# Level products in two bank groups, and x asked for one chunk earlier, in a two-layer diffusion step with linear attention and a mixture of experts

## The chip, the cores and the metric

The kernel runs on one core of one Trainium2 chip. The metric is the device time of one execution in microseconds (us). The core has a matrix engine (PE, TensorE), a vector engine (DVE), a scalar engine (ACT), a general engine (POOL, GpSimd) and a sync engine (SP) that here only issues transfers. All of them run their own instruction queues and meet at semaphores.

## What is computed

Two layers, each for two streams of 128 tokens (a context stream and a denoising stream) of width 1024, in float32. Cut to what matters here:

```python
def trunk_layer(x, cvec, lw, gla_s0, k_ctx, v_ctx):
    sh1, sc1, g1, sh2, sc2, g2 = ada_mod(cvec, lw['w_ada'], lw['b_ada'])   # silu(c) @ w_ada (1024 x 6144) + b_ada
    h = rms_norm(x, lw['norm_mix']) * (1 + sc1) + sh1
    gq, gk, gv, gg, glr, conv_in, nq, nk, nv = jnp.split(h @ lw['w_in'], split_points, axis=-1)
    gla_o, gla_state = gla_mixer(...)     # gated linear attention, forward and backward in time
    conv_o = conv_module(...)             # depthwise convolution, 31 taps
    na = attend_dense(...) or neighborhood_attention(...)
    x = x + g1 * (jnp.concatenate([gla_o, conv_o, na], axis=-1) @ lw['w_out'])
    h = rms_norm(x, lw['norm_ffn']) * (1 + sc2) + sh2
    return x + g2 * moe(h, ...), ...      # 64 experts of 1024 -> 256 -> 1024, top 8, and a shared one

# inside gla_mixer, for each of 4 heads and both directions:
attn[i, j] = sum_d q[i, d] * k[j, d] * exp(bc[i, d] - bc[j, d])   for j <= i, bc the running sum of log decays
o = attn @ v + (q * exp(bc)) @ s_prev
```

## The kernel before

**The start.** The modulation product silu(c) @ w_ada is cut into 12 chunks of 512 columns, 2 MB each. Four of them (`ADA_FIRST`) are made at the very start for layer 0: SP asks for them in order into the four slots of `ring`, and for the two halves of x (512 KB each) after chunk 1. PE makes `first_product(0)` and `first_product(1)`, 64 small matmuls each, as their chunks land. Then it waits for POOL's constants (`built`), turns x with `turn_x` (32 matmuls against a diagonal matrix that holds the inverse root of the mean square), makes `first_product(2)` and `(3)`, and shows the modulation (`modulation`). ACT copies each product out of its bank (`first_kept`) and, after the first two copies, squares x (four pieces with their sums), from which DVE works out the inverse root and `diagonal`. After `modulation`, DVE makes scale and shift (`scale_shift`) and both ACT and DVE write the normalized, transposed activations `hT` (`keep_hT`). The projections (`project`) then walk over the chunks of `w_in`, each in one of three ring slots; the first, `I_CONV`, is 2176 KB, the second, `I_NAX`, 3072 KB. SP asks for chunk n of this list only when the product that used the slot before has been made (for the first three: `first_done` 1, 2, 3). Between `I_NAX` and the next chunk SP also issues some 34 small transfers (gains, gate weights, states, the router), all of which PE waits for (`small_in`, `vec_in`) ahead of two small transposes at L785.

**The level loop.** For the linear attention, the triangle j <= i is cut into 7 levels (`LEVELS`), in each of which the decay factors into a part for i and a part for j. There are 8 groups g: 2 streams, 2 pairs of heads, 2 directions (`dr`). For each group

- PE makes the exponents (`decays(g)`), two groups ahead;
- ACT takes their exponential into `E` (two buffers);
- POOL multiplies it with q and k into `X` (`decayed`, 14 products a group, 15 from group 4 on; two buffers); group 0 is made by DVE;
- PE makes the 7 level products for the two heads (`pairs(g)`), and where dr is 0 an eighth (number `LEVELS`, q times k for the diagonal);
- DVE writes the masked level products into `att` (`combine(g)`): one multiplication where dr is 0, then 7 predicated copies;
- PE multiplies `att` with v (`outputs`), behind `pairs` of every second group, and last for group 7.

PE's order in the loop is `pairs(g)`, `decays(g + 2)`, `ada_step(5 + g)` while there are chunks of w_ada left, `outputs(g - 1)` where g is even. Layer 0 makes 12 further modulation chunks (8 of its own, 4 of the next layer), the last of them at g = 6; layer 1 makes 8, the last at g = 2. ACT, behind `E` of group 4, issues four transfers of the modulation bias (`load_bias`).

Level lv of head e is put in bank `(4, 6)[e] + lv // 4`: each head has two banks, and every level of both is shown at once by one signal, `pair_shown`. DVE gives back all four banks with its last copy, by `masked`, and `pairs(g)` waits for `masked` of group g - 1 before its first matmul.

**The experts.** Behind the mixer come the output projection, the router and a planner that sorts the experts by load (`order_ready`). Three experts are loaded ahead; SP streams the other 61 (3 MB each) from `order_ready` on into five slots, each transfer as PE frees its slot. PE works through 26 passes over them.

Of the kernel before, what the change touches and what calls it, by code (L numbers as in the profile page):

```python
# [25 lines left out]
P = 128  # L26
# [27 lines left out]
EPS = 1e-6  # L54
LEVELS = 7
HALF = P // 2
NEVER = -1e30
# [57 lines left out]
def placed():  # L115
# [48 lines left out]
    pT_shown=1, pT_ready=1, pv_shown=1, cat_na=1, decay_shown=8, E_ready=8, X_ready=8, pair_shown=16,  # L164
    masked=8, o_shown=8, go_ready=2, goT_shown=2, g1_shown=2, g1_kept=4, h_shown=2, h_copied=2,
    cat_gla=2, st_pre=1, st_exp=1, kd_ready=1, st_shown=1, st_kept=1, mix_shown=4, x_mid=4, logits_shown=2,
# [23 lines left out]
def build(nc, A):  # L190
# [10 lines left out]
    def past(name):  # L201

        return PER_LAYER[name] * current[0]
# [141 lines left out]
    def bank(b, lo=0, hi=512):  # L345
        return ps[:, b, lo:hi]
# [106 lines left out]
    with nc.Block() as block:  # L453
        @block.sync
        def _(sp):
            sp.dma_start(craw[:, 0, 0, :], A["c_ctx"].rearrange("(p k) -> p k", k=KT)).then_inc(s["c_loaded"], 16)
            sp.dma_start(craw[:, 0, 1, :], A["c"][0].rearrange("(p k) -> p k", k=KT)).then_inc(s["c_loaded"], 16)
            for n in range(ADA_FIRST):
                sp.dma_start(ada_weights(n), ada_columns(0, n)).then_inc(first_in[n], 16)
                if n == 1:  # L460
                    for st, name in ((0, "x_prompt"), (1, "x_sample")):
                        sp.dma_start(x[:, st, :], A[name][0]).then_inc(s["x_loaded"], 16)
            for layer in range(DEPTH):
# [12 lines left out]
                for n in range(PRE[layer]):  # L476
# [26 lines left out]
                    if n == 1:  # L503
# [12 lines left out]
                        if layer:  # L516
                            sp.wait_ge(s["built"], layer + 1)
                        for dr in range(2):
# [160 lines left out]
        def _(pe):  # L679
            pe.wait_ge(s["c_step"], 1)  # L680

            def first_product(n):

                pe.wait_ge(first_in[n], 16)
                ada_product(ada_weights(n), bank(FIRST_BANKS[n], 0, P)).then_inc(s["first_done"], 1)

            first_product(0)
            first_product(1)
            pe.wait_ge(s["built"], 1)
            pe.wait_ge(s["const_set"], len(CONSTANTS))  # L690
            for layer in range(DEPTH):
# [43 lines left out]
                if layer == 0:  # L735
                    for st in range(STREAMS):
                        turn_x(0, st)
                    first_product(2)
                    first_product(3)
                    pe.wait_ge(s["first_kept"], ADA_FIRST)  # L740
                    modulation(0, 6)
                else:
                    modulation(0, 6)
                    for st in range(STREAMS):
                        turn_x(0, st)
# [128 lines left out]
                def pairs(g):  # L874

                    st, a, dr = g // 4, g // 2 % 2, g % 2
                    pe.wait_ge(s["X_ready"], past("X_ready") + g + 1)
                    if g:
                        pe.wait_ge(s["masked"], past("masked") + g)
                    for lv in range(LEVELS + (dr == 0)):  # L880
                        for e in range(2):
                            r = slice(DK * e, DK * (e + 1))
                            out = bank((4, 6)[e] + lv // 4, P * (lv % 4), P * (lv % 4 + 1))
                            if lv < LEVELS:
                                last = mm(out, X[r, dr, lv, :], X[r, dr, lv, :], start=True, stop=True)  # L885
                            else:
                                last = mm(out, kT[r, a, P * st:P * (st + 1)], qT[r, a, P * st:P * (st + 1)],
                                          start=True, stop=True)
                            if lv == LEVELS - (dr != 0):
                                last.then_inc(s["pair_shown"], 1)  # L890

# [6 lines left out]
                def outputs(g):  # L898
                    st, a = g // 4, g // 2 % 2
                    if a == 0:  # L900
                        if st == 0:
                            pe.wait_ge(s["cat_na"], past("cat_na") + 1)
                        else:
                            pe.wait_ge(s["ada_kept"], past("ada_kept") + ADA_MADE[layer])
                    pe.wait_ge(s["masked"], past("masked") + g + 1)
# [52 lines left out]

                pe.wait_ge(s["masked"], past("masked") + 8)
                pe.wait_ge(s["cat_conv"], past("cat_conv") + 1)  # L960
# [259 lines left out]
        def _(act):  # L1220
# [7 lines left out]
            first_kept(0)  # L1228
            first_kept(1)
            act.wait_ge(s["x_loaded"], 32)  # L1230
# [10 lines left out]
            for layer in range(DEPTH):  # L1241
# [24 lines left out]

                if layer == 0:
                    first_kept(2)
                    first_kept(3)
# [262 lines left out]
        def _(dve):  # L1532
# [15 lines left out]
            for layer in range(DEPTH):  # L1548
# [42 lines left out]
                for st in range(STREAMS):  # L1591
                    diagonal(st, numbers(N_IN, 4)[:, st:st + 1])
                scale_shift(0, 6)
                if layer == 0:
# [77 lines left out]
                def combine(g):  # L1672

                    st, a, dr = g // 4, g // 2 % 2, g % 2
                    dve.wait_ge(s["pair_shown"], past("pair_shown") + 2 * g + 2)
                    if st == 1 and dr == 0:
                        dve.wait_ge(s["o_shown"], past("o_shown") + 2 * (a + 1))

                    def shown(lv):
                        at = P * (lv % 4)  # L1680
                        return ps[:, 4 + lv // 4:8:2, at:at + P]

                    out = att[:, a, :, :]
                    if dr == 0:
                        link(tt(out, shown(LEVELS), maskf[:, LEVELS, :].unsqueeze(1).broadcast_to([P, 2, P]), ALU.mult))
                    for lv in range(LEVELS):
                        w = P >> (lv + 1)
                        out_half, shown_half = (t.rearrange("p e (b a r) -> p e b a r", a=2, r=w)[:, :, :, 1 - dr, :]
# [4 lines left out]
                            shown_half)  # L1693
                        if lv + 1 < LEVELS:
                            link(last)
                    last.then_inc(s["masked"], 1)
                    dve.wait_ge(s["masked"], past("masked") + g + 1)

# [243 lines left out]
        def _(pool):  # L1942
# [6 lines left out]
            step(nc.gpsimd.tensor_tensor(key_col[:], key_col[:], expert_no[0:EXPERTS, :], ALU.add))  # L1949

            pool.wait_ge(s["const_set"], len(CONSTANTS))
            step(nc.gpsimd.tensor_tensor(key_row[:], key_row[:], wanted[0:EXPERTS, 0:EXPERTS], ALU.add))
            keep(ident[:], ALU.not_equal, 1.0, 0, [[-1, P]], 1)
            keep(flip[:], ALU.not_equal, 1.0, -(P - 1), [[1, P]], 1)
# [133 lines left out]
```

## Time and profile before

| | us |
|---|---|
| median of 3 runs | 1444.7 |
| lowest, highest | 1443.47, 1449.15 |
| the profiled execution | 1448.68 |
| its span, from the first to the last instruction | 1447.0 |
| PE busy | 1332.1 (92% of the span) |
| DVE, ACT, POOL busy | 545.5, 380.0, 109.3 |
| read from memory | 495.15 MB, 344 GB/s over the span |

Busy time is an average over stages. The chain of work that ended last, followed back from the end, tells more: at each step it goes to what released the waiting instruction. The profiled execution lies 4 us above the median.

### The profile page before, as it was taken

What the parts mean: (1) busy time and instruction counts of PE and PEld (TensorE: products, weight loads), DVE (VectorE), ACT (ScalarE), POOL (GpSimd) and SP (SyncE); (2) the same over time, 40 slices, a digit from 0 to 9 for tenths busy, and PEclk for the clock granted to TensorE, in tenths of its full rate; (3) what the DMA queues carried; (4) which work ended last, traced back from release to release, by engine and by line L of the source; (5) the groups of instructions that cost most, each with busy time, mean ns of one, the idle gap of its engine ahead of it and who ended that gap; (6) DMA issues with size and microseconds to landing.
All of it is one profiled execution on the core that took longest, in us unless ns stands there. A gap on an engine that the chain in (4) does not pass through costs nothing.

```text
span 1447.0 us, 28695 instructions
## 1 busy us (share of the span) xinstructions
PE 1332.1 (92%) x11906; PEld 694.5 (48%) x11957; DVE 545.5 (38%) x1356; ACT 380.0 (26%) x693; POOL 109.3 (8%) x356
## 2 busy tenths in 40 slices
PE   4999999998999798998789998999999989989995
PEld 4676856443444343443356665654344434434341
DVE  3291456233333233332235536443333323323322
ACT  1414214222223122222223331332222322322220
POOL 7300800000000000000000034000000000000000
PEclk8999999999999999999999999999999999999998
DMA  9665975899999999999965774659999999999995
GB/s 351 219 220 197 387 261 203 320 390 404 421 420 421 420 420 398 421 420 412 422 217 163 269 261 140 251 196 362 419 418 420 420 420 420 420 399 420 420 411 224
DMA packets 110467, 499.19 MB, mean 345 GB/s; under 512 B 14960, under 2 KB 20988, under 8 KB 60924
## 3 DMA queue, kind: packets, MB, share of 16 engines
q1 hardware_dynamic: 109820, 496.19, 86.1%
q8 instruction: 98, 1.61, 0.4%
q0 software_dynamic: 384, 1.05, 0.2%
q14 instruction: 37, 0.30, 0.1%
q10 hardware_dynamic: 128, 0.03, 0.0%
HBM read 495.15 MB, written 2.10 MB: 344 GB/s over the span
## 4 chain that ended last, share of the span: by engine, by line
PE 79%; DMA 10%; DVE 5%; ACT 3%; issue 2%; SPq 0%; DVEq 0%; ACTq 0%
PE ps L1085 26%; PE ps L1104 11%; PE ps L1071 8%; PE ps L1111 7%; DMA ring<-in_exp_w_up 5%; PE ps L777 5%; DMA store<-in_exp_w_up 4%; PE ps L774 4%; PE ps L955 4%; PE ps L376 3%; PE ps L885 2%; DVE ring L1691 2%; PE ps L721 1%; PE ps L1138 1%; DMA ring<-in_w_ada 1%
## 5 line engine op out<-in xcount | busy, mean ns | idle before, releaser
L1085 PE MATMUL ps<-ring,h 128*32 128x512 f32 x2592 | 374.7, 625 | 43.3 <-DMA store<-in_exp_w_up 24.7
L1085 PEld LDWEIGHTS ps<-ring,h 128*32 128x32 f32 x2592 | 105.7, 115 | 248.9 <-issue 248.9
L1085 PE MATMUL ps<-store,h 128*32 128x512 f32 x736 | 195.7, 611 | 13.5 <-DMA ring<-in_exp_w_up 11.3
L1104 PE MATMUL ps<-ring,work 128*32 128x512 f32 x1296 | 191.5, 598 | 1.5 <-ACT work L1479 1.5
L1071 PEld LDWEIGHTS ps<-tm,work 128*128 128x128 bf16 x2496 | 144.4, 98 | 44.3 <-issue 43.1
L1071 PE MATMUL ps<-tm,work 128*128 128x128 bf16 x2496 | 156.9, 219 | 0.3
L1866 DVE TENSOR_TENSOR work<-work,ps 128x256 f32<-128x256 f32 x52 | 21.9, 421 | 281.3 <-ACT work L1475 281.3
L1111 PE MATMUL ps<-s,hot 128*128 128x512 bf16 x350 | 108.2, 379 | 7.9 <-issue 7.9
L1872 DVE TENSOR_SCALAR store<-ps,sm 128x512 f32<-128x512 f32 x100 | 74.8, 748 | 103.3 <-PE ps L1104 103.3
L1484 ACT CAST s<-store 128x512 bf16<-128x512 f32 x100 | 61.8, 618 | 179.3 <-DVE store L1872 179.3
L777 PE MATMUL ps<-ring,store 128*128 128x512 f32 (+1 forms) x256 | 98.6, 540 | 0.4 <-ACT work L1298 0.4
L1104 PE MATMUL ps<-work 128*32 128x512 f32 x368 | 98.9, 598 | 0.0
L1475 ACT ACTIVATE work<-ps 128x256 f32<-128x256 f32 x52 | 19.9, 383 | 289.2 <-PE ps L1085 289.2
L1879 DVE TENSOR_TENSOR Y_third<-store,s 128x512 bf16<-128x512 f32 x100 | 69.2, 692 | 51.5 <-ACT s L1489 51.5
L1879 DVE TENSOR_TENSOR store<-store,s 128x512 f32<-128x512 f32 x100 | 69.2, 692 | 50.9 <-ACT s L1484 50.9
L1085 PEld LDWEIGHTS ps<-store,h 128*32 128x32 f32 x736 | 50.0, 113 | 73.7 <-issue 73.7
L1111 PE MATMUL ps<-Y_third,hot 128*128 128x512 bf16 x200 | 75.8, 379 | 0.0
L1489 ACT CAST s<-store 128x512 bf16<-128x512 f32 x100 | 61.8, 618 | 49.6 <-DVE store L1879 49.6
L1883 DVE TENSOR_SCALAR hot<-work 128x256 bf16<-128x256 f32 x50 | 14.7, 294 | 153.7 <-ACT work L1479 153.7
L1111 PEld LDWEIGHTS ps<-s,hot 128*128 128x128 bf16 x400 | 35.0, 98 | 77.3 <-issue 41.9
L1461 ACT COPY h<-ps 128x512 f32<-128x512 f32 x104 | 60.9, 586 | 41.8 <-PE ps L1071 41.8
L1479 ACT COPY work<-ps 128x512 f32<-128x512 f32 x52 | 30.4, 585 | 151.1 <-PE ps L1098 151.1
(325 smaller groups left out, 1449.6 us busy)
## 6 DMA issues: line engine op xcount, KB each, us to landing
ring<-in_exp_w_gate SPq DMA_DIRECT2D x102, 1024.0 KB, 12.6
ring<-in_exp_w_up SPq DMA_DIRECT2D x102, 1024.0 KB, 14.7
ring<-in_exp_w_down SPq DMA_DIRECT2D x102, 1024.0 KB, 15.6
ring<-in_w_ada SPq DMA_DIRECT2D x24, 2048.0 KB, 11.9
store<-in_exp_w_gate SPq DMA_DIRECT2D x26, 1024.0 KB, 16.1
store<-in_exp_w_up SPq DMA_DIRECT2D x26, 1024.0 KB, 18.0
work<-in_exp_w_down SPq DMA_DIRECT2D x26, 1024.0 KB, 13.8
ring<-in_w_in SPq DMA_DIRECT2D x6, 2048.0 KB, 12.6
```

What stands on the lines that cost most here:

```text
L774: last = mm(ps[0:w, b, 0:STREAMS * P], wt[:, kt, :], hT[:, kt, :], start=(kt == 0), stop=(kt == KT - 1))
L777: last = mm(bank(b, 0, w), hT[:, kt, P * st:P * (st + 1)], wt[:, kt, :], start=(kt == 0), stop=(kt == KT - 1))
L955: last = mm(bank(MIX_BANKS[2 * half + st]), cat[:, kt, P * st:P * (st + 1)], w[:, kt, :], start=(kt == HEADS), stop=(kt == HEADS - 1))
L1071: last = mm(bank(X_bank, P * k, P * (k + 1)), hs[:, part, st, KT // 2 * half + k, :], onehot[:, st], start=(st == 0 and part == 0), stop=( ...
L1085: last = mm(ps[first:first + TILE, 4, :], X_e[:, b, kt, first:first + TILE], gate_up(slot, kt), start=(kt == 0), stop=(kt == KT - 1))
L1104: last = mm(ps[first:first + TILE, y_bank, :], turn[:, P * j + first:P * j + first + TILE], down(slot, j, half), start=(j == 0), stop=(j = ...
L1111: last = mm(bank(2 * st + half), hot[:, st, :], part[:, 512 * half:512 * (half + 1)], start=False, stop=False, skip_group_check=True)
L1461: return nc.scalar.copy(X_e[:, b, KT // 2 * half:KT // 2 * (half + 1), :], bank(6).rearrange("p (k n) -> p k n", n=P))
L1484: nc.scalar.copy(Y_parts[0][:, cols], Y[:, cols]).then_inc(s["Y_part"], 1)
L1489: nc.scalar.copy(Y_parts[1][:, cols], Y[:, cols]).then_inc(s["Y_part"], 1)
L1872: ts(Y[:, cols], bank(7), place_weight, None, ALU.mult).then_inc(s["Y_kept"], 1)
L1879: tt((Y, Y_third)[i][:, cols], Y[:, cols], Y_parts[i][:, cols], ALU.subtract).then_inc(s["Y_left"], 1)
```

## The change

At the start, x is asked for between chunk 0 and chunk 1. POOL builds `ident` first, as soon as its memset is done, and signals `built` there; the other constants signal `built` a second time, and PE waits for that only ahead of `modulation`, DVE ahead of `scale_shift`. ACT squares x before it copies the product of chunk 1.

In the level loop the products stand in two groups: levels 7, 0, 1, 2 of both heads in banks 4 and 5, levels 3, 4, 5, 6 in banks 6 and 7. `pairs(g)` makes the first group, signals, makes the second, signals. `combine(g)` masks the first group, gives its banks back, then waits for and masks the second. `pairs(g)` waits for the two groups of g - 1 one by one. Matmuls, masks and their numbers are the same.

```diff
+LOW = (7, 0, 1, 2)
+HIGH = (3, 4, 5, 6)
+PLACE_OF = {lv: i for i, lv in enumerate(LOW + HIGH)}
-    masked=8, ...
+    masked=16, ...
 # SP, start
             for n in range(ADA_FIRST):
                 sp.dma_start(ada_weights(n), ada_columns(0, n)).then_inc(first_in[n], 16)
-                if n == 1:
+                if n == 0:
                     for st, name in ((0, "x_prompt"), (1, "x_sample")):
                         sp.dma_start(x[:, st, :], A[name][0]).then_inc(s["x_loaded"], 16)
 # PE, start
             first_product(0)
             first_product(1)
-            pe.wait_ge(s["built"], 1)
-            pe.wait_ge(s["const_set"], len(CONSTANTS))
...
                     first_product(2)
                     first_product(3)
+                    pe.wait_ge(s["built"], 2)
+                    pe.wait_ge(s["const_set"], len(CONSTANTS))
                     pe.wait_ge(s["first_kept"], ADA_FIRST)
                     modulation(0, 6)
 # PE, pairs(g)
-                    if g:
-                        pe.wait_ge(s["masked"], past("masked") + g)
-                    for lv in range(LEVELS + (dr == 0)):
-                        for e in range(2):
-                            out = bank((4, 6)[e] + lv // 4, P * (lv % 4), P * (lv % 4 + 1))
...
+                    for half, levels in enumerate((LOW, HIGH)):
+                        if g:
+                            pe.wait_ge(s["masked"], past("masked") + 2 * (g - 1) + half + 1)
+                        for lv in levels[1:] if levels is LOW and dr else levels:
+                            for e in range(2):
+                                at = P * (PLACE_OF[lv] % 4)
+                                out = bank(4 + 2 * half + e, at, at + P)
...
+                        last.then_inc(s["pair_shown"], 1)
 # ACT, start
             first_kept(0)
-            first_kept(1)
             act.wait_ge(s["x_loaded"], 32)
...
                 if layer == 0:
+                    first_kept(1)
                     first_kept(2)
 # DVE, ahead of scale_shift(0, 6)
+                if layer == 0:
+                    dve.wait_ge(s["built"], 2)
 # DVE, combine(g)
-                    dve.wait_ge(s["pair_shown"], past("pair_shown") + 2 * g + 2)
+                    dve.wait_ge(s["pair_shown"], past("pair_shown") + 2 * g + 1)
...
                     for lv in range(LEVELS):
+                        if lv == HIGH[0]:
+                            dve.wait_ge(s["pair_shown"], past("pair_shown") + 2 * g + 2)
...
-                        if lv + 1 < LEVELS:
+                        if lv in (LOW[-1], HIGH[-1]):
+                            last.then_inc(s["masked"], 1)
+                            dve.wait_ge(s["masked"], past("masked") + 2 * g + 1 + lv // HIGH[-1])
+                        else:
                             link(last)
-                    last.then_inc(s["masked"], 1)
-                    dve.wait_ge(s["masked"], past("masked") + g + 1)
 # POOL, start
+            pool.wait_ge(s["const_set"], 2)
+            keep(ident[:], ALU.not_equal, 1.0, 0, [[-1, P]], 1)
+            steps_done(pool)
+            pool.sem_inc(s["built"], 1)
             pool.wait_ge(s["const_set"], len(CONSTANTS))
             step(nc.gpsimd.tensor_tensor(key_row[:], key_row[:], wanted[0:EXPERTS, 0:EXPERTS], ALU.add))
-            keep(ident[:], ALU.not_equal, 1.0, 0, [[-1, P]], 1)
```

## Rows read from the trace of the kernel before

**Rows 1.** The page: its span, and the chain that ended last, by engine.

```profile
span 1447.0 us, 28695 instructions
...
PE 79%; DMA 10%; DVE 5%; ACT 3%; issue 2%; SPq 0%; DVEq 0%; ACTq 0%
```

**Rows 2.** Timeline of SP's queue, 0 to 48 us: start, us, instruction and count.

```profile
1.74 1.35 SPq L459 DMA_DIRECT2D ring<-in_w_ada  x2
...
7.05 0.52 SPq L462 DMA_DIRECT2D x<-in_x_sample  x1
...
20.49 6.45 SPq L402 DMA_DIRECT2D ring<-in_w_in  x2
...
46.59 0.58 SPq L402 DMA_DIRECT2D rbias<-in_router_bias  x1
```

**Rows 3.** Transfers of chunk 0, x_sample, chunk 3, `I_CONV`: us from issue to landing, last.

```profile
ring<-in_w_ada SPq DMA_DIRECT2D x1, 2048.0 KB, 8.8
...
x<-in_x_sample SPq DMA_DIRECT2D x1, 512.0 KB, 11.5
...
ring<-in_w_ada SPq DMA_DIRECT2D x1, 2048.0 KB, 22.1
...
ring<-in_w_in SPq DMA_DIRECT2D x1, 2176.0 KB, 15.3
```

**Rows 4.** Timeline of the engines, 14 to 54 us: start, us, instructions, [idle before <-releaser].

```profile
14.33 0.27 ACT L1226 COPY store<-ps 128x128 f32<-128x128 f32 x1 [11.20 <-PE ps L376]
...
16.08 3.41 PE L376 MATMUL ps<-ring,cs 128*32 128x128 f32 x64 [1.80 <-DMA ring<-in_w_ada]
...
22.42 0.23 DVE L1589 TENSOR_TENSOR sm<-sm 128x2 f32<-128x2 f32 x1 [12.20 <-ACT store L1260]
...
26.64 6.73 PE L721 MATMUL ps<-store,x 128*128 128x128 f32 x32 [7.15 <-DVE store L1573]
...
33.30 3.70 PE L376 MATMUL ps<-ring,cs 128*32 128x128 f32 x128
...
40.18 3.09 PE L770 MATMUL ps<-store,ring 128*32 128x256 f32 x16 [1.91 <-ACT store L1252]
...
53.76 0.31 PE L785 MATMUL ps<-ident,vec 37*128 37x37 f32 x2
```

**Rows 5.** The same view at the end of the level loop of layer 0.

```profile
185.74 2.57 DVE L1691 COPY_PREDICATED ring<-maskb,ps 128x128 f32<-128x128 uint16 x7 [2.63 <-PE ps L885]
...
188.36 0.71 PE L909 MATMUL ps<-work,ring 128*128 128x128 f32 x4 [1.08 <-DVE ring L1691]
```

**Rows 6.** The same view in the level loop of layer 1.

```profile
868.63 3.60 ACTq L389 DMA_DIRECT2D store<-in_b_ada  x4
...
873.44 4.06 POOL L669 TENSOR_TENSOR store<-h,work 128x64 f32<-128x64 f32 x14 [1.45 <-ACT h L1367]
873.52 1.83 PE L885 MATMUL ps<-store 64*128 64x128 f32 x28 [1.51 <-DVE ring L1691]
...
877.45 0.47 POOL L671 TENSOR_TENSOR ring<-h,work 128x128 f32<-128x128 f32 x1
...
894.60 0.71 PE L909 MATMUL ps<-work,ring 128*128 128x128 f32 x4 [1.05 <-DVE ring L1691]
```

**Rows 7.** PE's waits for masks, layer 0, layer 1: us in total, times, longest.

```profile
PE ps L885 <- DVE ring L1691: 1.0, 2, 0.7
...
PE ps L885 <- DVE ring L1691: 6.7, 6, 1.7
```

**Rows 8.** View of line L1691, layer 0: ns of one, min/median/max.

```profile
L1691 DVE COPY_PREDICATED ring<-maskb,ps x28: 293/302/452, 153.2 to 187.9; 128x128 f32<-128x128 uint16 x28
```

**Rows 9.** Busy time by stretch: PE, PEld, DVE, ACT, POOL (instructions), granted clock, DMA share, GB/s.

```profile
28.00:30.00 2.00, 2.00 (x12) 2.00 (x11) 0.00 (x0) 0.00 (x0) 2.00 (x7) 0.50 1.05 397
...
879.46:882.87 3.41, 3.41 (x28) 2.57 (x25) 0.80 (x3) 0.00 (x0) 3.07 (x11) 0.53 0.67 268
```

**Rows 10.** The same view, for most of the expert passes of layer 0.

```profile
500.00:716.00 216.00, 198.36 (x1876) 87.08 (x1881) 70.70 (x136) 54.59 (x96) 0.00 (x0) 0.96 1.00 415
```

More of the change, by code:

```diff
@@ L164 @@
     pT_shown=1, pT_ready=1, pv_shown=1, cat_na=1, decay_shown=8, E_ready=8, X_ready=8, pair_shown=16,
-    masked=8, o_shown=8, go_ready=2, goT_shown=2, g1_shown=2, g1_kept=4, h_shown=2, h_copied=2,
+    masked=16, o_shown=8, go_ready=2, goT_shown=2, g1_shown=2, g1_kept=4, h_shown=2, h_copied=2,
     cat_gla=2, st_pre=1, st_exp=1, kd_ready=1, st_shown=1, st_kept=1, mix_shown=4, x_mid=4, logits_shown=2,
@@ L516, in _ @@
                         if layer:
-                            sp.wait_ge(s["built"], layer + 1)
+                            sp.wait_ge(s["built"], layer + 2)
                         for dr in range(2):
@@ L877, in pairs @@
                     pe.wait_ge(s["X_ready"], past("X_ready") + g + 1)
-                    if g:
-                        pe.wait_ge(s["masked"], past("masked") + g)
-                    for lv in range(LEVELS + (dr == 0)):
-                        for e in range(2):
-                            r = slice(DK * e, DK * (e + 1))
-                            out = bank((4, 6)[e] + lv // 4, P * (lv % 4), P * (lv % 4 + 1))
[L884 to L890, printed above, removed]
+                    for half, levels in enumerate((LOW, HIGH)):
[3 more added lines that the diff above has]
+                            for e in range(2):
+                                r = slice(DK * e, DK * (e + 1))
+                                at = P * (PLACE_OF[lv] % 4)
+                                out = bank(4 + 2 * half + e, at, at + P)
+                                if lv < LEVELS:
+                                    last = mm(out, X[r, dr, lv, :], X[r, dr, lv, :], start=True, stop=True)
+                                else:
+                                    last = mm(out, kT[r, a, P * st:P * (st + 1)], qT[r, a, P * st:P * (st + 1)],
+                                              start=True, stop=True)
+                        last.then_inc(s["pair_shown"], 1)
                 def prior(a, e):
@@ L904, in outputs @@
                             pe.wait_ge(s["ada_kept"], past("ada_kept") + ADA_MADE[layer])
-                    pe.wait_ge(s["masked"], past("masked") + g + 1)
+                    pe.wait_ge(s["masked"], past("masked") + 2 * (g + 1))
                     for e in range(2):
@@ L957, in mix @@
                     return last
-                pe.wait_ge(s["masked"], past("masked") + 8)
+                pe.wait_ge(s["masked"], past("masked") + 16)
                 pe.wait_ge(s["cat_conv"], past("cat_conv") + 1)
@@ L1679, in shown @@
                     def shown(lv):
-                        at = P * (lv % 4)
-                        return ps[:, 4 + lv // 4:8:2, at:at + P]
+                        half, at = PLACE_OF[lv] // 4, P * (PLACE_OF[lv] % 4)
+                        return ps[:, 4 + 2 * half:6 + 2 * half, at:at + P]
                     out = att[:, a, :, :]
@@ L1693, in combine @@
                             shown_half)
-                        if lv + 1 < LEVELS:
+                        if lv in (LOW[-1], HIGH[-1]):
+                            last.then_inc(s["masked"], 1)
+                            dve.wait_ge(s["masked"], past("masked") + 2 * g + 1 + lv // HIGH[-1])
+                        else:
                             link(last)
-                    last.then_inc(s["masked"], 1)
-                    dve.wait_ge(s["masked"], past("masked") + g + 1)
                 dve.wait_ge(s["proj_done"], past("proj_done") + len(UNITS_IN))
```

## The prediction

> **What bounds the kernel now.** I read the page first. Its chain of waits is four fifths PE and a tenth transfers [rows 1], and line by line it shows two kinds of stretch. In the expert passes the memory decides: the 16 transfer engines are busy all the time (share 1.00, 415 GB/s) while PE has gaps [rows 10]. Everything before the experts, in both layers, is PE's chain with DVE and ACT in its gaps. The expert stream starts when the planner has sorted, so time won ahead of it should reach the end in full: the stream is as long as before and starts earlier.
>
> Then the timelines of the two places that the change touches. **The start:** chunk 0 lands at 1.74 + 8.8 = 10.5 us [rows 2, 3], its product is done at 14.3 [rows 4]. Chunk 1 comes at 16.08, its product ends at 19.5 [rows 4]. Only then does ACT square x, though x_sample landed at 7.05 + 11.5 = 18.55 [rows 2, 3]; the squares end with DVE's start at 22.42, and 4.2 us later, at 26.64, PE turns x [rows 4]. PE stood idle for 7.15 us. From there PE, ACT and DVE hand over directly until the projections (L770 at 40.18) and PE has no gap worth the name to L785 at 53.76 [rows 4]. **The level loop:** PE waits for masks 1.0 us in layer 0, where the modulation products fill the time that DVE masks, and 6.7 us in layer 1, where they run out after group 2 [rows 7]. In both layers the last group stands alone: PE, then 2.57 us of masks, then `outputs` [rows 5, 6].
>
> **The start, step by step.** Same bytes, other order, on a queue that is served in order. x_sample takes the place behind chunk 0: two halves of x took 18.55 - 16.08 = 2.5 us behind chunk 1, so it lands at about 13.1, and chunk 1 where x_sample landed, at 18.55.
>
> - ACT: copy of product 0 until 14.6, squares at once. They took 22.42 - 19.5 - 0.27 = 2.65 us [rows 4], so DVE starts at 17.3 and the diagonal is ready for PE at 17.3 + 4.2 = 21.5. `built` is no wait: POOL's `ident` needs two memsets, a few us into the run.
> - PE: product 1 from 18.55 for 3.41 us [rows 4], to 22.0. This now decides, not DVE. `turn_x` starts at 22.0 instead of 26.64 and takes up to 6.73 us, to 28.7. In the rows the granted clock was 0.50 there, the lower of the two levels (1.2 of 2.4 GHz) [rows 9]; PE had been idle before it. After the change it comes straight out of a product and may get the high level sooner.
> - Products 2 and 3 took 3.70 us together [rows 4], to 32.4. If `turn_x` is faster, chunk 3 decides: issued at about 8.2, landed 22.1 us later at 30.3 [rows 2, 3], product done at 32.2. Either way 32.3 instead of 37.0: a gain of 4.7.
> - Late next is the weight chunk of the first projection: 20.49 + 15.3 = 35.8 [rows 2, 3], and its bytes are not moved. L770 wanted to start at 40.18 - 4.7 = 35.5. It starts at 35.9: gain 4.3.
> - Then the small transfers. SP issues the last of them, the router's bias, at 46.59 [rows 2], behind a backlog that the change doesn't shorten. No row shows when it landed: after 46.59 + 0.58 = 47.2, and before 53.76, when PE found it there [rows 2, 4]. PE will ask at 53.76 - 4.3 = 49.5. Little is queued ahead of it by then, so I put it nearer the first, at 49 to 50: up to 0.5 us may be lost (more is rival 1). A second product at the low clock ahead of the projections could cost some tenths more, while L770 itself may run shorter, since `hT` is further along when its weights come.
>
> I take 4.2 for the start, bounds 3.6 and 4.7. All later stages of layer 0 are triggered from PE's products, transfers too, and move along. ACT's later copy of product 1 costs nothing: it is hidden in `turn_x`.
>
> **The level loop, step by step.** The number of matmuls, masks and copies is the same. New are one wait and one signal per group on PE and DVE; they fall where DVE had to wait for its own copy anyway. Banks are now given back in halves. DVE's copies are 0.30 us each, the two finest 0.45 [rows 8]: the second group (levels 3 to 6) is 1.6 us of the 2.57, so `pairs` of the next group can start 1.6 us sooner, and DVE itself starts some 1.0 us sooner, after half of a 1.83 us group.
>
> - Layer 0: both waits (1.0 us) go. Late next is PE itself, which has no other gap in the loop. At the end, DVE has masked the first group of group 7 while PE makes the second; behind the last product there remain 1.6 us instead of 2.6. Gain 1.0 + 0.9 = 1.9. Bounds 1.6 and 2.0. The chunks of w_ada landed ahead of their use and are asked for as PE frees slots, so they move along.
> - Layer 1: if nothing else came late, 6.7 + 0.9 = 7.6 would go. But POOL is next. From group 5 on it needs 4.06 + 0.47 = 4.5 us for each X [rows 6]. X of group 5 started at 873.44, behind ACT, which issues four bias transfers for 3.60 us to 872.23 [rows 6]; these start when the last modulation product is copied, and that comes 1.0 us earlier, as in layer 0. So X(5) starts at 872.4, and three of them back to back end at 885.9. `pairs(7)` follows, 1.83 us to 887.9, then 1.6 us of masks and the handovers: `outputs(7)` at 889.75 instead of 894.60 [rows 6]. Gain 4.85. In the rows a stretch of this loop (879.46 to 882.87) ran at a granted clock of 0.53 [rows 9], after PE had waited much of the time before it. With this stretch again, the exponents of group 7 come late and about 1.2 us is given back: 3.6. Nothing tells which, so I take 4.2.
>
> **The sum.** 4.2 + 1.9 + 4.2 = 10.3 us. The profiled execution's span of 1447.0 becomes 1436.7, its 1448.68 becomes 1438.4; it lies 4 us above the median, so from 1444.7 I forecast 1434.4, which is 0.7% less. About 0.5% (7.2 us) is what a measurement of this kernel can tell from no change.
>
> **Rivals.**
>
> 1. *The start gains little, because the small transfers are late next.* SP asks for the second projection chunk only after product 1, now at 22.0 instead of 19.5. If the 34 small issues behind it move by these 2.5 us, instead of being hidden by the backlog, PE waits at L785 and the start gives 4.2 - 2.5 = 1.7: total 7.8, 1436.9 us. Against it: the issue of the two chunks took 6.45 us from 20.49 on [rows 2], so the queue was full to 26.9 anyway. Chance 0.13.
> 2. *The level loop hardly shortens in layer 1,* since a chain from POOL to ACT to PE was already equally late, hidden behind the mask wait in the profile. Then layer 1 gives only the 0.9 at the end: 4.2 + 1.9 + 0.9 = 7.0, 1437.7 us. For it: X(4) to X(7) follow ACT with little room. Chance 0.13.
> 3. *What is won is lost in the experts.* The stream's length depends on when slots come free and on clock stretches in PE's waits; an earlier start may just lengthen PE's waits for it. If half is lost: 5 us, 1439.7. Against it: the stream has no trigger that isn't itself moved. Chance 0.11.
> 4. *Slower: DVE and POOL exclude each other.* Once DVE masks a first group while POOL multiplies, each POOL product would wait for a DVE copy. If POOL's 4.5 us and DVE's 3.0 add up, a group takes 7.5 us instead of about 5.5, twelve groups (2 to 7, both layers) cost 24 us, and less 4.2 the kernel is 20 us slower, 1465. It decides from the point where a group of X takes over 5.5 us with its copies. Against it: POOL's 14 products took 4.06 us beside copies too [rows 6]. Chance 0.03.
>
> Beside rival 4 stands a rule of the Trainium skill, "SBUF — State Buffer", section "SBUF: two separate sides": a port pair is shared between DVE and GpSimd as an exclusive lock, which a DVE operation with two SBUF inputs takes against a GpSimd operation that reads SBUF. By that rule the predicated copies, which read a mask in SBUF but their data in PSUM, would not lock; were they to count, the sum would be rival 4's. The trace agrees with the first reading. As to the clock, "TensorE: Matmul & The Clock Gate", section "What's actually happening", says that the throttled state is the default and activity releases it; the 0.50 behind PE's 7.15 us pause agrees, and by it `turn_x` could only be shorter than in my sum, which chunk 3 then hides.
>
> **How the numbers follow.** Forecast 0.60, rivals 0.13, 0.13, 0.11, 0.03. The likeliest case spans 9.1 to 11.6 us by its bounds; with rivals 1 to 3 and a run-to-run spread of 1 to 2 us the range is 1431 to 1441. Faster by over 0.5%: nearly all of the forecast and half of rival 1, 0.67; within 0.5%: 0.30; slower 0.03.
>
> **What the profile after would show.** `turn_x` at 22.0; L770 at 35.9 with PE waiting for the `in_w_in` transfer; L785 at 49.5 and, if late, a wait for a small transfer. In the loop of layer 0 no mask wait ahead of `pairs` and its `outputs(7)` 6.1 us earlier than before; in layer 1 waits of PE for POOL instead of DVE, X from group 5 back to back, `outputs(7)` 10.3 earlier. POOL's group at 4.5 us. The expert stage as long as before, to 1 us. I am wrong if the start moves by less than 3.6, if DVE's copies or POOL's products grow beside each other, or if the expert stage takes up what was won.

## The result and the profile after

The changed kernel took 1442.0 us (median of 20 executions, 1437.4 to 1445.2), the kernel before, run beside it, 1444.6 (20 executions). The ratio is 0.9978, with a 95% interval of 0.9969 to 0.9987: 3.2 us are gone by the ratio (1.9 to 4.5; the two medians lie 2.5 apart), where 10.3 were forecast. The interval does not reach 1, so there is a gain, but it is a third of the forecast. The time lies 1 us outside the stated range, on its slow side.

The two profiled executions would mislead here. The one of before took 1448.68 us, 4 over its median; the one of after took 1440.59, 1.4 under its own. They lie 8.1 us apart, two and a half times what the timed executions say. So the stages below are read from several executions.

The page after: its span, and the chain that ended last, by engine (rows of before in [rows 1]).

```profile
span 1438.9 us, 28713 instructions
...
PE 77%; DMA 12%; DVE 3%; ACT 3%; SPq 2%; issue 2%; POOL 1%; ACTq 0%; DVEq 0%
```

DVE has lost two hundredths of the chain; its masks, 2% of it before, are no longer in the list. DMA has won two and SP's queue, which had none, also has two. Something that a transfer and SP's issues decide is new on the chain. The timeline of the start in the profile after shows where (start, us, instructions, idle time before and its releaser), against [rows 4]:

```profile
14.36 0.63 ACT L1263 ACTIVATE store<-x 128x512 f32<-128x512 f32 x1
...
17.04 0.20 DVE L1593 TENSOR_TENSOR sm<-sm 128x2 f32<-128x2 f32 x1 [6.82 <-ACT store L1263]
...
18.38 3.23 PE L379 MATMUL ps<-ring,cs 128*32 128x128 f32 x64 [4.24 <-DMA ring<-in_w_ada]
...
21.54 3.84 PE L722 MATMUL ps<-store,x 128*128 128x128 f32 x32
...
30.58 3.02 PE L379 MATMUL ps<-ring,cs 128*32 128x128 f32 x64 [3.31 <-DMA ring<-in_w_ada]
...
37.51 3.22 PE L773 MATMUL ps<-store,ring 128*32 128x256 f32 x16 [1.93 <-ACT store L1255]
...
46.99 0.58 SPq L405 DMA_DIRECT2D rbias<-in_router_bias  x1
...
52.26 0.31 PE L788 MATMUL ps<-ident,vec 37*128 37x37 f32 x2 [0.56 <-DMA rbias<-in_router_bias]
```

`turn_x` begins 5.1 us sooner, behind product 1 without a gap. Chunk 3 makes PE wait 3.31 us, the first projection starts 2.7 us sooner than in [rows 4], and the small transposes (now L788) only 1.5. They are behind the last small transfer, the router's bias, which SP issued at 46.99 and which landed 5.2 us later. Here PE waited only 0.56 us for it. In the third profile of the same kernel it waited 4.38, and lost more behind that; this is its timeline, and two stretches of it by busy time (PE, PEld, DVE, ACT, POOL, granted clock as a share of the full 2.4 GHz, DMA share, GB/s):

```profile
53.29 0.43 PE L788 MATMUL ps<-ident,vec 37*128 37x37 f32 x2 [4.38 <-DMA rbias<-in_router_bias]
53.65 5.98 PE L777 MATMUL ps<-store,ring 128*128 128x256 f32 x16
```

```profile
51.00:52.00 1.00, 0.00 (x0) 0.00 (x0) 0.00 (x0) 0.00 (x0) 0.00 (x0) 0.71 0.81 261
...
52.00:54.00 2.00, 0.71 (x3) 0.64 (x4) 0.00 (x0) 0.22 (x1) 0.00 (x0) 0.50 0.97 344
```

PE went idle at 48.91; the clock fell within the wait, in the stretch from 51 to 52, and the last 16 matmuls of the first projection, which begin at 0.50, took 5.98 us. In the profile after, which waited 0.56 us, the same 16 took 3.72:

```profile
52.50 3.72 PE L777 MATMUL ps<-store,ring 128*128 128x256 f32 x16
```

The level loop went as forecast. Its end in layer 0 and its second half in layer 1, against [rows 5] and [rows 6]:

```profile
185.03 0.71 PE L913 MATMUL ps<-work,ring 128*128 128x128 f32 x4 [0.19 <-DVE ring L1699]
...
862.06 3.64 ACTq L392 DMA_DIRECT2D store<-in_b_ada  x4
...
866.91 4.04 POOL L672 TENSOR_TENSOR store<-h,work 128x64 f32<-128x64 f32 x14 [1.50 <-ACT h L1371]
870.90 0.45 POOL L674 TENSOR_TENSOR ring<-h,work 128x128 f32<-128x128 f32 x1
871.32 4.04 POOL L672 TENSOR_TENSOR store<-h,work 128x64 f32<-128x64 f32 x14
871.41 3.23 PE L890 MATMUL ps<-store 64*128 64x128 f32 x28 [2.05 <-POOL ring L674]
...
885.32 0.71 PE L913 MATMUL ps<-work,ring 128*128 128x128 f32 x4 [0.18 <-DVE ring L1699]
```

And PE's waits in the two loops, against [rows 7] (us in total, times, longest; the first line stands in the views of both layers, the second in that of layer 1):

```profile
PE ps L913 <- DVE ring L1699: 0.2, 1, 0.2
...
PE ps L890 <- POOL ring L674: 4.2, 2, 2.1
```

No wait for masks is left ahead of `pairs` in either layer, and `outputs` of the last group waits 0.2 us instead of 1.1. In layer 1 POOL makes X of group 5 and of group 6 back to back (866.91, 871.32) and PE waits for it, which is what was forecast to come next.

### The profile page after: what moved, and what is told of

It reads as the page before. It is cut to its first block, busy times and chain, and to the rows that moved or that the text cites. A ratio compares the mean times of both kernels' runs of the same rounds, so it can differ in the third digit from the quotient of the medians.

```text
span 1438.9 us, 28713 instructions
## 1 busy us (share of the span) xinstructions
PE 1327.0 (92%) x11906; PEld 691.9 (48%) x11957; DVE 545.0 (38%) x1356; ACT 380.1 (26%) x693; POOL 109.0 (8%) x356
## 4 chain that ended last, share of the span: by engine, by line
PE 77%; DMA 12%; DVE 3%; ACT 3%; SPq 2%; issue 2%; POOL 1%; ACTq 0%; DVEq 0%
PE ps L1089 26%; PE ps L1108 11%; PE ps L1075 8%; PE ps L1115 7%; DMA ring<-in_exp_w_up 5%; PE ps L780 5%; DMA store<-in_exp_w_up 4%; PE ps L959 4%; PE ps L777 3%; PE ps L379 3%; SPq L405 2%; DMA ring<-in_w_ada 2%; PE ps L890 1%; PE ps L722 1%; PE ps L1142 1%
## 5 line engine op out<-in xcount | busy, mean ns | idle before, releaser
L1075 PEld LDWEIGHTS ps<-tm,work 128*128 128x128 bf16 x2496 | 144.4, 98 | 44.3 <-issue 43.1
L1465 ACT COPY h<-ps 128x512 f32<-128x512 f32 x104 | 61.0, 586 | 41.8 <-PE ps L1075 41.8
```

Source lines behind the costliest of these rows:

```text
L1075: last = mm(bank(X_bank, P * k, P * (k + 1)), hs[:, part, st, KT // 2 * half + k, :], onehot[:, st], start=(st == 0 and part == 0), stop=( ...
L1465: return nc.scalar.copy(X_e[:, b, KT // 2 * half:KT // 2 * (half + 1), :], bank(6).rearrange("p (k n) -> p k n", n=P))
```

## Experiments

Each kernel was timed in rounds beside the kernel before on the same chip. A ratio is turned into us with 1445.4.

**The two parts alone, and both kernels again.** `start_only` is the change without its edits to the level loop; `loop_only` has those alone:

```diff
 # loop_only: the whole start as before; here SP and ACT of it
-                if n == 0:
+                if n == 1:
...
+            first_kept(1)
             act.wait_ge(s["x_loaded"], 32)
```

> The start's part alone; the level loop as before. Theory (small transfers are the next late thing): in the profile the last small transfer lands at about 52 us, so the transposes behind the first projection come 1.5 us earlier than before (53.76 to 52.3), not 4.2; the level loops give nothing; the total is 1 to 2 us shorter, which the timing hardly tells from none. Rival (the start's gain varies from execution to execution and is 4 us in most of them): the total is 4 us shorter. Rival (the expert stages give back what is won ahead of them): the total is not shorter at all.

Measured: 1.0013 (1.0002 to 1.0025), 1.9 us slower than before.

> The level loop's part alone; the start as before. Theory (the pre-expert parts keep what the profile shows): the loop of layer 0 is 1.8 us shorter, that of layer 1 3.8 us, POOL's products are the last to come in layer 1; the total is 5 to 6 us shorter. Rival (the expert stages give back): the loops are shorter by these amounts, but the total by only 1 to 2 us, and the stretches from the last group's outputs to the end of each layer are longer by the rest.

Measured: 0.9949 (0.9929 to 0.9968), 7.4 us faster.

> The changed kernel again, for a second profile of it. If the expert stages give back, the two stretches behind the level loops add up to 3 to 5 us more than in the next run's profile, in this profile as in the first; if the first profiles differed only by chance, the sums vary by 1 to 2 us without a sign, and the total differs from that of the kernel before by 7 us.

Measured: 0.9971 (0.9956 to 0.9985), 4.2 us faster. A third timing, `after_third`, agrees within the intervals:

> The changed kernel a third time, beside the filler on one chip. Theory: 3 to 4 us less than before, the level loop begins between 144.3 and 147.3 us, by how long PE waited for the router's bias and whether the clock fell there.

Measured: 0.9978 (0.9963 to 0.9992), 3.2 us.

> The kernel before again, for a second profile of it. The stretches: start to the first group of level products 145.8 us, level loops 42.6 and 41.8, the stretch from the last group's outputs in layer 0 to the first group in layer 1 664.5, from the last outputs of layer 1 to the end 552.4 in the first profile. Its total lay 4 us over the median, so in this one these last two should be shorter by about 4 together if they are what varies.

Measured: 0.9995 (0.9985 to 1.0004): no difference is seen where there is none.

So the gain is the loop's, and the start, from which 4.2 us were expected, gave nothing. Its trace shows the new wait. The timeline of `start_only`:

```profile
35.46 3.11 PE L770 MATMUL ps<-store,ring 128*32 128x256 f32 x16 [2.09 <-DMA ring<-in_w_in]
...
51.67 0.31 PE L785 MATMUL ps<-ident,vec 37*128 37x37 f32 x2 [2.51 <-DMA rbias<-in_router_bias]
...
51.91 5.41 PE L774 MATMUL ps<-store,ring 128*128 128x256 f32 x16
```

and busy time around the wait:

```profile
51.00:52.00 1.00, 0.33 (x3) 0.29 (x3) 0.00 (x0) 0.00 (x0) 0.00 (x0) 1.00 0.95 333
53.00:54.00 1.00, 1.00 (x4) 0.76 (x3) 0.00 (x0) 0.00 (x0) 0.00 (x0) 0.50 1.00 354
56.00:57.00 1.00, 1.00 (x7) 0.87 (x6) 0.00 (x0) 0.00 (x0) 0.00 (x0) 1.00 0.31 119
```

The first projection starts at 35.46 (35.9 forecast). PE then waits 2.51 us for the router's bias, and the granted clock, still 1.00 in the wait, is 0.50 behind it: 16 matmuls take 5.41 us instead of 3.72. A repetition gave the same picture, a wait of 2.48 us and 5.30 us behind it:

> The start's part alone again, for a second profile and a second timing beside the next run. Theory (PE reaches its wait for the small transfers earlier, and the wait of 2.5 us or more lets the clock fall): again 0 to 3 us slower than before, the transposes released by the router's bias at 51.5 to 52.5 us, the first projection's last unit behind them at 5 us or more instead of 3.7. Rival (the first timing was chance): as fast as before or faster by 1.5 us.

Measured: 1.0003 (0.9992 to 1.0014), 0.4 us slower, which is not told from no change.

**Waiting later for the transfers that are late.** The two transposes need none of the last three small transfers. These get a signal of their own, for which PE waits only ahead of the pointwise product of the convolution:

```diff
-small_in=352
+small_in=304, late_in=48
 # SP: weights of the pointwise product and the router, router bias
-dma_in(sp, wpw[:], ..., s["small_in"])   # and wr, rbias
+dma_in(sp, wpw[:], ..., s["late_in"])    # and wr, rbias
 # PE, ahead of the pointwise product
+                pe.wait_ge(s["late_in"], past("late_in") + 48)
```

> The changed kernel, with the last three of the 22 small transfers (pointwise weights, router weights and bias, 544 KB of 34 small issues) on a signal of their own that PE waits for only before the pointwise product. Theory (these three are what lands late, the router's bias last, at 52 us): PE's wait ahead of the transposes is gone or under 0.5 us, they come at 49.5, total 3 to 5 us less than the changed kernel's. Rival (all small ones land late, since SP issues them one by one until 47 us): the wait shrinks by 1 to 2 us only.

Measured: 0.9940 (0.9926 to 0.9954), 8.7 us faster than before, and in a second run:

> The fastest kernel so far again (the whole change with the late signal), beside the three others on one chip. Theory: 8 us less than before (0.994 to 0.995), and 1 to 2 us less than the previous run, which is what the start's part is worth when nothing holds it up; my forecast for it was 4.2.

Measured: 0.9939 (0.9921 to 0.9957), 8.8 us. It is the fastest version; its intervals end where those of the changed kernel begin. The timeline of `late_split`:

```profile
50.32 0.31 PE L788 MATMUL ps<-ident,vec 37*128 37x37 f32 x2
50.56 3.72 PE L777 MATMUL ps<-store,ring 128*128 128x256 f32 x16
```

and the stretch in which the third profile of the changed kernel had a clock of 0.50:

```profile
52.00:54.00 2.00, 2.00 (x11) 1.77 (x10) 0.00 (x0) 0.00 (x0) 0.00 (x0) 1.00 1.03 390
```

The wait is gone, and the fall of the clock with it. The same edit on each part alone:

> The start's part alone, with the last three small transfers on a signal of their own that is waited for before the pointwise product. Theory: without the wait the start's part is worth what the first profiles show between kernels that don't wait, 1.5 us at the level loop (143 to 144.5 against 145.8), so 1 to 3 us less than before, and 3 us less than the start's part alone. Rival (the start's part costs something else, in later stages): still slower than before.

Measured: 0.9988 (0.9975 to 1.0001), 1.7 us faster than before (the interval just takes in no change), where the start with the wait was 1.9 and 0.4 slower.

> The level loop's part and the late signal, with the start of before. Theory: with the start of before PE reaches the small transfers within 2 us after they land, so the late signal gives next to nothing here: 6 to 7 us less than before, like the loop's part alone. Rival (the late signal is worth something by itself): as fast as the next run, 8 to 9 us less than before.

Measured: 0.9963 (0.9947 to 0.9978), 5.3 us, not more than `loop_only` (7.4, interval 4.6 to 10.3). So no gain of the edit by itself is seen: in the three profiles with the start of before and the one shared signal PE never waited there. It mends what the new start brought. Beside `late_split_again`, timed on the same chip, this kernel also says what the new start is worth with nothing in its way: 3.5 us (8.8 less 5.3), where 1 to 2 were expected; the two intervals overlap a little.

**Asking earlier instead.** In layer 0 the small transfers are issued ahead of the second projection chunk:

```diff
-                    if n == 1:
+                    if n == (1 if layer else 0):
```

> The changed kernel with one thing more: in layer 0 SP asks for the small transfers ahead of the second projection chunk instead of behind it. Theory (the landing of the small transfers at 51.7 to 52.4 us is the floor that took the start's gain, and PE's wait for it lets the clock fall): the transposes come at 49.5 us or earlier without a wait, the clock stays at its higher level behind them, and the total is 4 to 6 us less than the changed kernel's, some 10 us less than the kernel before. Rival (what the start wins is lost in the experts anyway): the transposes come earlier, the total stays within 1 us of the changed kernel's.

Measured: 0.9948 (0.9935 to 0.9962), 7.5 us, which is 3.3 to 4.3 less than the changed kernel's timings; 4 to 6 were expected, and the transposes at 49.5 or earlier. The timeline of SP and PE:

```profile
40.04 0.58 SPq L405 DMA_DIRECT2D rbias<-in_router_bias  x1
...
50.97 0.31 PE L788 MATMUL ps<-ident,vec 37*128 37x37 f32 x2
```

> The level loop's change and the early small transfers, but the start of before (x behind chunk 1). Theory: with the start of before the small transfers were hardly waited for, so moving them gives 0 to 1 us: the total is that of the loop's change alone, 6 to 7 us less than before, and the difference to the previous kernel, 4 us, is what asking for x earlier is worth once nothing holds it up. Rival (the order of the small transfers is worth something by itself, by whatever it does to the queue): this kernel is as fast as the previous one.

Measured: 0.9957 (0.9943 to 0.9971), 6.2 us. The difference to the previous kernel is 1.3 us and not the 4 expected, and their intervals overlap. Again the edit shows a gain only with the new start. Two different ways to have these transfers there when PE asks bring back 3.3 to 4.3 us (`early_small`) and 4.5 to 5.6 us (`late_split`) against the changed kernel, and neither shows a gain with the old start: the new start's loss lies in when they arrive against when PE asks.

**Is it the wait or the clock?** 24 further matmuls (`ident` by `ident`, into a bank that nobody reads at that time) were put behind the last matmul ahead of the wait, so that PE would be busy instead of idle. Twelve in a second version:

```diff
+                if layer == 0:
+                    for _ in range(24):       # 12 in filler12
+                        mm(bank(3, 0, P), ident[:], ident[:], start=True, stop=True)
```

> The changed kernel with 24 matmuls of the identity with itself, into an unused bank, ahead of PE's wait for the small transfers in layer 0; about 2.8 us of work that nothing needs. It parts the wait from the clock. Theory: the transposes come at 52 us as before this edit (the wait is only filled), but the stretch behind them, up to the level loop, is 92.0 us in every profile instead of 93.9 to 94.9, and the total is 1 to 2 us less than the changed kernel's. Rival (the wait itself is the whole loss): the total is the same or, by added work, longer.

Measured: 0.9998 (0.9988 to 1.0007), 0.3 us faster than before.

> The changed kernel with 12 matmuls of the identity ahead of PE's wait for the small transfers in layer 0. In the first filler, 24 took 5.5 us and outlasted the wait; 12 take 2.8 us and should just fill it. Theory (about half of what the start loses is the clock that falls in the wait): the transposes stay at 52 us, the clock stays at its higher level behind them, the stretch to the level loop is 92.0 us, the loop begins at 144.0 to 144.5, and the total is 1.5 to 3 us less than the changed kernel's beside it. Rival (the wait alone is the loss): the total is the changed kernel's.

Measured: 0.9975 (0.9962 to 0.9989), 3.6 us, as the changed kernel. Inconclusive, both. The timelines of `filler` and of `filler12`:

```profile
49.67 5.52 PE L787 MATMUL ps<-ident 128*128 128x128 f32 x48
55.12 0.31 PE L791 MATMUL ps<-ident,vec 37*128 37x37 f32 x2
```

```profile
51.88 2.84 PE L787 MATMUL ps<-ident 128*128 128x128 f32 x24
54.65 0.31 PE L791 MATMUL ps<-ident,vec 37*128 37x37 f32 x2
```

Each of these matmuls leaves two records, so the 24 took 0.23 us each, twice what I had reckoned. In both kernels the filling ended behind the landing, so its own time took the place of what it was to save; and in the profile of `filler12` PE got there only at 51.88, when there was little wait left to fill. That the clock stays up behind the filling is seen from the stage times below, but how much of the loss is wait and how much clock rests on these stage times alone, not on a timed difference.

## Why the prediction was wrong

Three stages from the profiles, in us from the start of the span. A transposes: start of the small transposes. B: from there to the start of the level loop of layer 0. C: start of the level loop.

| kernel | wait | A transposes | B | C loop starts |
|---|---|---|---|---|
| before, before_again | none | 53.76, 54.09 | 92.03, 92.04 | 145.8, 146.1 |
| loop_only, loop_early_small, loop_late_split | none | 51.79, 52.33, 53.52 | 92.04, 92.03, 92.04 | 143.8, 144.4, 145.6 |
| after | 0.6 | 52.26 | 92.03 | 144.3 |
| after_again, after_third | 3.4, 4.4 | 52.42, 53.29 | 94.91, 94.41 | 147.3, 147.7 |
| start_only, start_only_again | 2.5, 2.5 | 51.67, 52.12 | 93.88, 93.66 | 145.6, 145.8 |
| late_split, again, start_late_split, early_small | none | 50.32, 51.19, 50.30, 50.97 | 92.03, 92.03, 92.03, 92.04 | 142.4, 143.2, 142.3, 143.0 |
| filler, filler12 | none | 55.12, 54.65 | 92.04, 92.04 | 147.2, 146.7 |

The level loop starts at 145.1 in the mean of the five profiles with the old start, at 146.1 in the five with the new start and the wait, at 142.7 in the four with the new start and no wait. The start is worth 2.4 us without the wait and costs 1.0 with it; timed alone, 1.7 faster and 1.2 slower (the mean of two). Within a group the profiles vary by 0.9 to 3.4 us, so these differences of means hold to about 1 us.

**Which step failed.** "Then the small transfers." With the bounds 47.2 and 53.76 for the landing I put it "nearer the first, at 49 to 50", since little was queued ahead of it by then, and charged up to 0.5 us for the wait. When PE would ask was right: 49.5 forecast, 49.7 in the mean of the five profiles with the wait (48.9 to 51.7). The landing was not: 51.7 to 53.3, 52.4 in the mean, so PE waited 2.5 to 4.4 us in four of the five. The chain of waits of the third profile of after shows who decided (its last pieces in order of time: start, us, what):

```profile
46.63 0.47 SPq L405
47.10 0.04 issue
47.15 6.10 DMA rbias<-in_router_bias
53.24 0.04 issue
53.29 0.43 PE ps L788 x2
```

Issued at 47.15, visible to PE 6.1 us later; in the other four profiles with the wait it was 5.2, 5.0, 4.4 and 4.7. SP's train of issues hardly moved (46.2 to 46.7 with the old start, 46.3 to 47.4 with the new), as I had said, so PE came sooner to a signal that came when it always had. That it did is seen where the bias has a signal of its own; with the old start, in `loop_late_split`, it was issued at 46.66 and took (last number, us):

```profile
rbias<-in_router_bias SPq DMA_DIRECT2D x1, 32.0 KB, 5.2
```

It landed at 51.9, as in the new start's profiles, and PE made the transposes only at 53.52. With the new start it was 5.8, 6.5 and 5.0 us (`late_split`, `late_split_again`, `start_late_split`). So the premise held in the main and the conclusion didn't: in the profile after little moved just ahead of the issue at 46.99 (two transfers of 256 KB had been issued in the 2 us before it),

```profile
46.00:47.00 1.00, 1.00 (x6) 0.88 (x5) 0.00 (x0) 0.00 (x0) 1.00 (x2) 1.00 0.20 34
```

The share of the transfer engines' time was 0.20, at 34 GB/s, and the transfer still needed 5.2 us where I had left it 2.4 to 3.4. The bound of 53.76 was a real warning: it said only that the transfer had landed by the time PE came. The Trainium skill, "DMA: Bandwidth & Descriptors", section "Rules for kernel authors", says to issue a transfer early and to wait on its semaphore late; the runs agree: waiting later gave 8.7 us for 3.2 to 4.2 (`late_split`), asking earlier 7.5 (`early_small`). The same page of the Trainium skill, section "Anatomy of one DMA", puts the fixed part of a transfer at about 2 us, for the path through GpSimd; the 4.4 to 6.5 us here, from issue to landing of a 32 KB transfer on SP's queue, are well over it, and how much of them is fixed no run parts.

**What made it larger.** Where PE waited 2.5 us or more, B is 1.6 to 2.9 us longer, since the granted clock fell to 0.50 in the wait or behind it. I had counted PE's low clock behind a pause at `turn_x` and in the loop of layer 1, and not that a new wait could bring such a stretch. Behind the wait of 0.56 us it didn't come (B is 92.03). The Trainium skill, "TensorE: Matmul & The Clock Gate", section "What's actually happening", says that the throttled state is the default and that activity releases it; 0.50 behind these waits and 1.00 without them agree.

**The start was also read too large.** Even without the wait it is worth 2.4 us and not 4.2. The first projection starts at 40.18 in [rows 4], but at 39.3 in the mean of the five profiles with the old start (37.3 to 41.0, behind a `turn_x` that began anywhere from 25.23 to 27.61): 0.8 of what I expected to win was this one execution's own lateness. In the four profiles with the new start and no wait it starts at 36.4 in the mean, where 35.9 was forecast: 0.5 more, most of it from `late_split_again` (37.46), where product 3 took 3.61 us at the low clock. And from there to the transposes it is 14.3 us in the mean of these four, 13.8 in the five: another 0.5. More of the low clock behind PE's pause then lies in the projection (six stretches of 1 us at 0.50 in `early_small`, three in before), but 0.5 is small against what these profiles vary by (13.1 to 15.0), so that this is the reason isn't shown. 4.3 less 1.9 is 2.4. The wait with its clock then takes 3.4, which leaves a loss of 1.0.

**The rest of the start, step by step.** Right: x lands ahead of chunk 1, and DVE starts at 17.04 (forecast 17.3). `turn_x` starts at 21.5 to 22.9 (forecast 22.0); it took 3.84 us instead of 6.73 (up to 4.86 in other profiles), so chunk 3 decides, which was named as the other way to the same time. PE waits for `in_w_in` at the first projection in all but one of the profiles in which product 3 ran at the high clock (`start_only`: 2.09 us); in the profile after, that wait was ACT's instead, since product 3 itself took 3.02 us.

**The level loop.** Right in kind and size. Layer 0 is 40.3 to 41.0 us long in the profiles with the new loop against 42.3 to 42.7 without: in the profile after 40.74 for 42.57, 1.8 for a forecast of 1.9 (`filler`, at 41.65, is the exception). Layer 1 is found at two lengths with either loop, by whether a stretch of low clock lies in it: 41.7 to 41.8 and 40.6 us with the old loop, 37.9 and 36.2 to 36.6 with the new. Like against like that is 3.9 and about 4.2 for a forecast of 4.2. But 4.2 was the middle of two cases, both from a profile with the stretch: 3.6 if it stays, 4.85 if it goes. These measured 3.9 and 5.2 to 5.6, so both cases were put a little low. In the profile after the stretch stood at `pairs` of group 5, the one behind the wait of 2.05 us for POOL (columns as in the stretches above):

```profile
871.40:874.80 3.40, 3.39 (x30) 3.26 (x32) 0.94 (x4) 0.00 (x0) 3.40 (x13) 0.56 1.12 383
```

POOL's pace decides there, as forecast. The loop alone was timed at 7.4 us, and at 6.2 and 5.3 with the edits that bring nothing there: 6.3 in the mean, for 6.1. One slip in the sum changes nothing: the lower bounds of its terms (3.6, 1.6, 3.6) add up to 8.8 and not 9.1.

**The rivals.** Rival 1 came nearest: the small transfers are late next. But it had SP's issues move by 2.5 us with product 1, and they came 0.4 later in the mean; in the profile after, the issue of the two big chunks ended at 27.15 instead of 26.94, as the case against it said. It priced this at 2.5 us; what happened costs 3.4 us of the stage and makes the start a loss. Rival 2 did not happen. Rival 3 isn't seen: from the first matmul of the experts to the last down product there are, in layer 0 and layer 1, 471.65 and 472.18 us before and 470.26 and 472.83 after. But over all sixteen profiles these stages vary by 1.5 us to either side. In layer 0 they tend to be longer where they start earlier, by some 0.2 us for each us, which so few profiles do not tell from chance; in layer 1 they are not. So half of the gain is not lost, but a small part could be. Nor is a loss needed to close the sum: the two parts timed alone (1.2 slower, 6.3 faster) make 5.1 us, the whole change was timed at 3.2 to 4.2, and the intervals of the parts are about 3 us wide. Rival 4 is refuted by the rows of both engines' operations beside each other (ns of one: min, median, max). After:

```profile
L1699 DVE COPY_PREDICATED ring<-maskb,ps x28: 294/302/459, 150.0 to 184.5; 128x128 f32<-128x128 uint16 x28
...
L672 POOL TENSOR_TENSOR store<-h,work x98: 307/318/355, 144.4 to 178.0; 128x64 f32<-128x64 f32 x98
```

Before, for POOL; DVE's stand in [rows 8]:

```profile
L669 POOL TENSOR_TENSOR store<-h,work x98: 313/323/365, 146.0 to 180.6; 128x64 f32<-128x64 f32 x98
```

302 ns for 302, 318 for 323: neither grows where the two now run beside each other.

**What stays open.** Why the router's bias takes 4.4 us in one execution and 6.5 in another (SP issues a 2 MB chunk right behind it; no run shows whether that matters), and why the low clock behind PE's pauses falls on different stages of the start from one execution to the next, so that PE arrives at the wait anywhere from 48.9 to 51.7. And how the loss parts between wait and clock in the timed executions.

## What to carry to other kernels

Where a change starts PE earlier, list every signal that PE finds ready today, and for each ask when it came, not only that it was there; a transfer whose landing the trace doesn't show is priced at its late bound until something shows otherwise. One semaphore for a train of small transfers makes the first user wait for the last: give those that are needed later a signal of their own (here 4.5 to 5.6 us of 1440, for one more wait). Before a sum is built on a stage of one profiled execution, ask how that execution stands to the median; a gap of 4 us is as large as the effects that were to be forecast.

## What the runs showed of the hardware that was not expected

Behind a wait of PE of 2.5 us the same 16 matmuls took 5.3 to 5.4 us instead of 3.72, behind one of 3.4 us 6.49, behind one of 4.4 us 5.98; one of 0.56 us left them at 3.72. The last of some 34 small transfers needed 4.4 to 6.5 us from issue to landing in nine profiles, though it is only 32 KB. And the same kernel started its level loop at 144.3, 147.3 and 147.7 us in three profiles, longest where it waited longest (0.6, 3.4, 4.4 us) for that transfer.
